# A transformer layer on eight cores: own-token products moved into the loading rounds of x, bias added at eviction, angle doublings on GpSimd

## The chip, the cores and the metric

The kernel runs on the 8 cores of one Trainium2 chip. Each core has TensorE (matmuls, PE in the profile), VectorE (DVE), ScalarE (ACT), GpSimd (POOL) and SyncE (SP, which here only issues DMAs). The metric is the device time of the slowest core in microseconds (us), lower is better. The cores do not exchange data; each works out 128 of the 1024 tokens of the output and recomputes what it needs of the tokens before its own.

## The reference

One layer of a streaming encoder. What matters for the change is the state space branch (the function for `_s5`) and the forget gates:

```python
z = x @ w_in + b_in
fq, fk, fv, ff, su, cq, ck, cv, g_fox, g_ssm, g_ca = jnp.split(z, ...)
cum = jnp.cumsum(jax.nn.log_sigmoid(ff), axis=1)        # forgetting attention
...
dt = jnp.exp(log_dt)[:, None]
mag = jnp.exp(lr * dt)
ar, ai = mag * jnp.cos(li * dt), mag * jnp.sin(li * dt)  # lr, li: rates of the states
gr = ((ar - 1.0) * lr + ai * li) / den                   # scales the input matrices b_re, b_im
xr = einsum('bsgc,gpc->bsgp', su, bbr)                   # input of each state
h[s] = (ar + i ai) * h[s-1] + (xr + i xi)                # complex scan over all tokens
y = Re(C h) + d * su
```

After it come three attention and projection stages, a cross attention to 256 memory tokens and a gated feed-forward network, each with a layer norm. The change touches only the start: the projections `su` and `ff`, and the tables of the scan.

## The kernel before

**Tokens and pieces.** A core sees x as 1026 columns: 896 tokens before its own (`PRIOR`, seven blocks of 128, `NPB`), and 130 own columns (`OWN`). The 1024 channels are 8 rounds k of 128 (`KD`). Weights come as slots of 1 MB, two pieces each; slots 0 and 1 are the 512 columns of `su`, 2 and 3 those of `fk`, then `fv`, `ck`, `cv`.

**Split products.** A product that needs float32 accuracy over many tokens is done as three faster ones: ScalarE copies x and the weights to a rounded high part (`XH`, `WH`), VectorE subtracts it for the low part (`XL`, `WL`), TensorE multiplies high by high, high by low and low by high. Own tokens go straight in float32 from `XRAW` and `RAW` (two instructions in the trace for one matmul).

**The start on TensorE** (`pe_first`). It multiplies ones by ones 12 times (L555), then for each round k as x and the weights land, 7 high-high, 7 low, 7 low products for the 7 blocks of prior tokens (L560) in 7 PSUM banks. Then `pe_su_bias` adds the bias of `su` with two more matmuls of one row each per block (L547), 32 matmuls make the forget logits (L571), and `pe_own` makes the own-token inputs in four blocks of 8 matmuls (L584). With slot 1 the seven blocks of the other half of `su` follow (`pe_block`, 24 products each, L601, and again two for the bias), then eight transposes (L1621), the first five blocks of `fk` (L609) and transposes of the table `TT` (L1633) that VectorE has made (`phases`, `table_rows`).

**The other engines at the start.** ScalarE splits each round's weights and x (L1444, L1445), loads constants of the states, does Exp and Sin, splits slot 1, and copies every block out of PSUM (`act_block`). VectorE makes the low parts (L1807, L1810), the angle of one step (`first_step`), doubles it seven times (`doubled(m)`, L1781 to L1802, ten small operations each), makes the input matrices, the forget sums, and then `phases` (powers of the rotation, L1872 to L1884) and `table_rows` (L1890, L1891). GpSimd clears tiles, issues small loads after round 5 of x has landed, the load of the valid keys and the store of the forget sums. SyncE issues all loads of x and of the weights, in order; slot 1 waits for round 5 of x (`X_AHEAD`).

**What sets the order.** Each engine runs its instructions in the order of the program, and semaphores tie them together. There is no scheduler. Later, the scan (VectorE and GpSimd in turn, L708 to L771) runs beside the blocks of `cv`.

## Time and profile before

| | us |
|---|---|
| median of 3 runs | 600.62 |
| lowest, highest run | 599.16, 600.88 |
| profiled execution, device time | 599.76 |
| its span on the slowest core (core 0) | 597.9 |
| spans of the eight cores | 597.9, 597.0, 594.7, 595.3, 596.0, 595.0, 595.1, 596.3 |
| TensorE busy | 581.5 (97%) |
| VectorE busy | 332.1 (56%) |
| ScalarE busy | 207.7 (35%) |
| GpSimd busy | 91.9 (15%) |

The span runs from the first to the last instruction of a core. A busy TensorE may still run at half its clock, so its busy share has to be read with the granted clock (PEclk; 1.00 is 2.4 GHz, 0.50 is 1.2 GHz). A matmul's duration in the trace overlaps with the next one's; the distance from start to start is what it costs.

### The profile page before, as it was taken

How to read it: one execution, taken by the hardware profiler on the slowest of the kernel's cores; microseconds unless marked ns; L12 is line 12 of the kernel's file. 1: busy time of each engine (PE TensorE's matmuls, PEld its weight loads, DVE VectorE, ACT ScalarE, POOL GpSimd, SP SyncE). 2: the span in 40 equal slices, each digit the busy share in tenths (PEclk: the TensorE clock that was granted, in tenths of full speed). 3: DMA queues.
4: the chain of work that ended last, by engine and by line, in shares of the span. 5: the costliest groups of instructions: out<-in, count | busy, mean ns of one | idle time of the engine just before them, and what ended most of it. 6: DMA issues, size and time to landing. Idle time of an engine off the chain costs nothing.

```text
span 597.9 us, 11825 instructions; the slowest of 8 cores (594.7 to 597.9 us)
## 1 busy us (share of the span) xinstructions
PE 581.5 (97%) x4907; PEld 549.4 (92%) x4907; DVE 332.1 (56%) x907; ACT 207.7 (35%) x423; POOL 91.9 (15%) x159
## 2 busy tenths in 40 slices
PE   6999999999999999999999999999999999999994
PEld 6989988799999999987889999999999999999994
DVE  3779993364888872023651725533613177445894
ACT  3728303221222211234552545141424153114670
POOL 3400000000045663502312440000101000000000
PEclk8999999999999999999999999999999999999998
DMA  8704203010012325599997864999774999999201
GB/s 231 242 7 139 74 1 140 1 71 1 2 71 72 107 76 146 144 292 327 289 337 251 271 206 152 314 329 341 266 254 157 280 335 331 295 306 293 77 1 36
DMA packets 19610, 108.56 MB, mean 182 GB/s; under 512 B 3346, under 2 KB 4914, under 8 KB 8420
## 3 DMA queue, kind: packets, MB, share of 16 engines
q1 hardware_dynamic: 15408, 97.01, 49.3%
q0 software_dynamic: 3568, 10.73, 6.6%
q8 instruction: 39, 0.64, 0.4%
q10 hardware_dynamic: 580, 0.06, 0.1%
q14 instruction: 15, 0.12, 0.1%
HBM read 107.23 MB, written 0.56 MB: 180 GB/s over the span
## 4 chain that ended last, share of the span: by engine, by line
PE 84%; DVE 6%; POOL 5%; issue 2%; DMA 1%; ACT 1%; DVEq 0%; SPq 0%; POOLq 0%
PE PS L521 31%; PE PS L601 12%; PE PS L1697 8%; PE PS L609 8%; PE PS L1210 5%; PE PS L560 4%; PE PS L538 2%; PE PS L822 2%; PE PS L836 2%; DVE YG L726 2%; PE PS L643 1%; DMA RAW<-in_w_slots 1%; PE PS L884 1%; PE PS L584 1%; POOL HHX L770 1%
## 5 line engine op out<-in xcount | busy, mean ns | idle before, releaser
L601 PE MATMUL PS<-WH,XH 128*128 128x256 f32 x280 | 80.0, 286 | 0.0
L521 PE MATMUL PS<-XF,RAW 128*128 128x130 f32 (+1 forms) x704 | 79.0, 275 | 0.0
L521 PEld LDWEIGHTS PS<-XF,RAW 128*128 128x128 f32 x704 | 78.9, 191 | 0.0
L601 PE MATMUL PS<-WL,XH 128*128 128x256 f32 x280 | 78.5, 280 | 0.0
L601 PE MATMUL PS<-WH,XL 128*128 128x256 f32 x280 | 78.5, 280 | 0.0
L521 PE MATMUL PS<-XRES,RAW 128*128 128x130 f32 x512 | 60.0, 276 | 0.0
L521 PEld LDWEIGHTS PS<-XRES,RAW 128*128 128x128 f32 x512 | 58.3, 190 | 1.2 <-issue 1.0
L601 PEld LDWEIGHTS PS<-WH,XH 128*128 128x128 f32 x280 | 52.7, 188 | 2.0 <-ACT VC L622 0.2
L601 PEld LDWEIGHTS PS<-WL,XH 128*128 128x128 f32 x280 | 52.8, 188 | 0.0
L601 PEld LDWEIGHTS PS<-WH,XL 128*128 128x128 f32 x280 | 52.7, 188 | 0.0
L609 PE MATMUL PS<-XH,WH 128*128 128x512 f32 (+1 forms) x128 | 46.7, 365 | 0.0
L609 PE MATMUL PS<-XH,WL 128*128 128x512 f32 (+1 forms) x128 | 46.0, 359 | 0.0
L609 PE MATMUL PS<-XL,WH 128*128 128x512 f32 (+1 forms) x128 | 46.0, 359 | 0.0
L930 DVE CUSTOM_DVE_ANT_0 SB<-PS,MB 128x1024 f32<-128x1024 f32 (+1 forms) x16 | 16.4, 1025 | 33.6 <-PE PS L822 17.2
L500 DVE TENSOR_TENSOR WKL<-RAW,WKH 128x1024 fp32r<-128x1024 f32 x16 | 18.9, 1221 | 20.5 <-ACT WKH L493 20.5
L609 PEld LDWEIGHTS PS<-XH,WH 128*128 128x128 f32 x128 | 24.1, 188 | 3.6 <-issue 0.4
L609 PEld LDWEIGHTS PS<-XH,WL 128*128 128x128 f32 x128 | 24.1, 188 | 2.9
L609 PEld LDWEIGHTS PS<-XL,WH 128*128 128x128 f32 x128 | 24.1, 188 | 2.7
L1248 DVE TENSOR_TENSOR WDL<-RAW,WDH 128x1024 fp32r<-128x1024 f32 (+1 forms) x24 | 25.7, 1128 | 0.0
L1210 PE MATMUL PS<-WDH,HPH 128*128 128x256 f32 x88 | 25.0, 284 | 0.0
L1210 PE MATMUL PS<-WDL,HPH 128*128 128x256 f32 x88 | 24.9, 283 | 0.0
L1210 PE MATMUL PS<-WDH,HPL 128*128 128x256 f32 x88 | 24.9, 283 | 0.0
(385 smaller groups left out, 1228.4 us busy)
## 6 DMA issues: line engine op xcount, KB each, us to landing
RAW<-in_w_slots SPq DMA_DIRECT2D x87, 1024.0 KB, 7.7
XRAW<-in_xT SPq DMA_DIRECT2D x8, 513.0 KB, 8.6
MB<-cum_scratch POOLq DMA_DIRECT2D x8, 512.0 KB, 16.4
MB<-in_rel POOLq DMA_DIRECT2D x8, 320.0 KB, 9.2
RAW<-in_w_slots SPq DMA_DIRECT2D x8, 128.0 KB, 11.6
MRAW<-in_memT POOLq DMA_DIRECT2D x1, 1024.0 KB, 17.9
XRES<-in_x_own POOLq DMA_DIRECT2D x1, 520.0 KB, 9.6
GROW<-in_g_row POOLq DMA_DIRECT2D x1, 512.0 KB, 11.0
```

What stands on the lines that cost most here:

```text
L500: dve.tensor_tensor(WKL[HOME[n]][:, c], RAWS[HOME[n]][:, c], WKH[i % 2][:, c].bitcast(F32), ALU.subtract).then_inc(mem_lo, 1)
L521: mm = pe.matmul(dst[:, f, t], w[:, c0:c0 + P], x[:, k, t], start=(k == 0), stop=(k == nk - 1))
L538: mm = pe.matmul(dst[:, f, :], w[:, c0:c0 + P], cg[:, k, :], start=(k == 0), stop=(k == KD - 1))
L560: pe.matmul(bank(block_bank(b))[:, 0:256], x_[:, k, P * b:P * b + P], w0_slice(w_, k), start=(k == 0 and x_ is xh and w_ is wh), stop=False)
L601: mm = pe.matmul(dst[:, 0:256], x_[:, k, p0:p0 + P], w_(q)[:, w], start=(k == 0 and x_ is xh and w_ is wh), stop=(k == KD - 1 and x_ is xl ...
L609: mm = pe.matmul(dst[:, 0:n], w_(q)[:, w], x_[:, k, p0:p0 + n], start=(k == 0 and i == 0), stop=(k == KD - 1 and i == 2))
L726: sc = dve.tensor_tensor_scan(yg(m), decay, yg(m), SP[:, (21 + m) * ST + j:(21 + m) * ST + j + 1], ALU.mult, ALU.add)
L822: mm = pe.matmul(PS[:, c0:c0 + w], q[r, p, HALO:OWN], keys[r, p, k0 + c:k0 + c + w], start=True, stop=(kind != "fox" or not last))
L930: dve.tensor_tensor_reduce(prob_tile(u)[:, 0:n], PS[:, c0:c0 + n], bias, 1.0, LOWEST, ALU.add, ALU.max, MX[:, b:b + 1]).then_inc(s_sum, 1)
L1210: mm = pe.matmul(dst, hp_tile(x, k), w, start=(k == 0 and i == 0), stop=(k == FF_TILES - 1 and i == 2))
L1248: dve.tensor_tensor(WDL[HOME[q // 2]][:, c0:c0 + w], raw_piece(q)[:, 0:w], WDH[d % WD_RING][:, 0:w].bitcast(F32), ALU.subtract).then_inc(w ...
L1697: mm = pe.matmul(dst[:, f, :], a, b, start=(k == 0 and t == 0), stop=(k == KD - 1 and t == 2))
```

## The change

- The own-token products (`pe_own`) are taken apart by round: two rounds' worth (eight matmuls) stand ahead of the products of rounds 3, 5 and 7, the last two behind round 7. They write to banks 6 and 7, and the forget logits to bank 0. The two pieces of slot 1 are loaded on their own, after rounds 2 and 5 of x.
- The bias of `su` is no longer added by matmuls. Its row is loaded to all partitions (`SUBB`) with a column of flags (`VCOL`), and VectorE evicts each of the 14 blocks of prior tokens with one scalar_tensor_tensor, bias times flag plus PSUM. ScalarE copied them before.
- The seven doublings of the angle go from VectorE to GpSimd, 11 operations each with 6 waits on itself; `phases` waits for the last.
- SyncE, not GpSimd, issues the load of the valid keys and the store of the sums, ahead of the load of slot 4.
- 24 multiplications of ones stand at the start of TensorE, not 12. The rates are waited for in round 1, not 0; small loads go out after round 4, not 5.
- The order on ScalarE and VectorE follows: slot 1 is split in round 5 and after round 7; the splits of slots 2 and 3 stand between the stages of the setup.

```diff
+OWN_ROUND, OWN_LAST = {3: (0, 1), 5: (2, 3), 7: (4, 5)}, (6, 7)
+SECOND_AFTER = (2, 5)
+FF_BANK = 0
...
 def block_bank(j):
     if j < OUTER:
         return j if j < OUTER - 1 else 7
-    return (j - OUTER) % 4 if j < SU_BLOCKS else j % 3
+    if j < U1:
+        return 6 if j < U1 - 1 else 7
+    return 1 + (j - U1) % 4 if j < SU_BLOCKS else j % 3
...
-X_AHEAD = 5
+EXP_STEP, SIN_STEP, STEP_STEP = 3, 14, 21
+X_AHEAD = 4
+DOUBLED_STEPS = 7 * 6
...
-            if h == 0:
+            if n == 1:
+                act.wait_ge(second[h], 16)
...
-        def pe_su_bias(pe, j):
-
-            _, _, a, b = BLOCKS[j]
-            for part in (SUBH, SUBL):
-                mm = pe.matmul(bank(block_bank(j))[:, 0:256], VROWR[:, P * b:P * b + P],
-                               part[:, 256 * a:256 * a + 256], start=False, stop=(part is SUBL))
-            mm.then_inc(blk_done, 1)
...
+        def pe_own(pe, k):
+
+            pe.wait_ge(xraw[k], 32)
+            pe.wait_ge(second[k // 4], 16)
+            for f in range(4):
+                w = raw_piece(2 * (f // 2) + k // 4)
+                c0 = k % 4 * 256 + f % 2 * P
+                col = block_col(OWN0 + f)
+                mm = pe.matmul(bank(block_bank(OWN0 + f))[:, col:col + OWN], w[:, c0:c0 + P],
+                               XRAW[:, k * NX + PRIOR:(k + 1) * NX], start=(k == 0 and f == 0),
+                               stop=(k == KD - 1 and f >= 2))
+                if k == KD - 1:
+                    mm.then_inc(blk_done, 1)
...
-            for _ in range(12):
+            for _ in range(24):
                 pe.matmul(bank(7)[:, 0:P], ONES[:, :], ONES[:, :], start=True, stop=True)
             for k in range(KD):
+                for own in OWN_ROUND.get(k, ()):
+                    pe_own(pe, own)
                 for x_, w_, done in ((xh, wh, x_hi), (xh, wl, w0_lo), (xl, wh, x_lo)):
                     pe.wait_ge(done, k + 1)
                     for b in range(OUTER):
...
-            pe.wait_ge(sub_hi, 2)
-            pe.wait_ge(sub_lo, 1)
-            for j in range(OUTER):
-                pe_su_bias(pe, j)
+                        last = k == KD - 1 and x_ is xl
+                        mm = pe.matmul(bank(block_bank(b))[:, 0:256], x_[:, k, P * b:P * b + P], w0_slice(w_, k),
+                                       start=(k == 0 and x_ is xh and w_ is wh),
+                                       stop=(last and b < OUTER - 1))
+                        if last:
+                            mm.then_inc(blk_done, 1)
+            for own in OWN_LAST:
+                pe_own(pe, own)
             pe.wait_ge(wff_ready, 1)
-            pe.wait_ge(xraw[KD - 1], 32)
+            pe.wait_ge(u_free, 1)
...
+                    mm = pe.matmul(bank(FF_BANK)[FFM * c:FFM * c + FFM, 0:FFT], wf[:, k, :],
+                                   XRAW[:, x0:x0 + FFT], start=(k == 0), stop=(k == KD - 1))
...
-        def pe_own(pe, j):
-
-            s, _, a, _ = BLOCKS[j]
-            if j == OWN0 + 2:
-                pe.wait_ge(raw[HOME[1]], 16)
-            pe.wait_ge(blk_free, bank_before(j) + 1)
-            for k in range(KD):
-                w = raw_piece(2 * s + k // 4)
-                c0 = k % 4 * 256 + a % 2 * P
-                mm = pe.matmul(bank(block_bank(j))[:, 0:OWN], w[:, c0:c0 + P],
-                               XRAW[:, k * NX + PRIOR:(k + 1) * NX], start=(k == 0), stop=(k == KD - 1))
-            mm.then_inc(blk_done, 1)
...
+        def dve_u_block(dve, j):
+
+            _, _, a, b = BLOCKS[j]
+            c = slice(256 * a, 256 * a + 256)
+            dve.wait_ge(blk_done, U1 if j == OUTER - 1 else j + 1)
+            dve.scalar_tensor_tensor(utok[:, b, c], SUBB[:, c], VCOL[:, b:b + 1], bank(block_bank(j))[:, 0:256],
+                                     ALU.mult, ALU.add).then_inc(u_free, 1)
...
-            sp_.wait_ge(xraw[X_AHEAD], 32)
-            for n in range(1, N_SLOTS):
+                if k in SECOND_AFTER:
+                    h = SECOND_AFTER.index(k)
+                    sp_.dma_start(raw_piece(2 + h), w_slots[1][:, h * PC:(h + 1) * PC]).then_inc(second[h], 16)
+            for n in range(2, N_SLOTS):
+                if n == RING:
+                    sp_.wait_ge(ff_done, 1)
+                    sp_.dma_start(VK8[0:8, :], valid_k).then_inc(vk_loaded, 16)
+                    sp_.wait_ge(cum_ready, 1)
+                    sp_.dma_start(cum_scratch, FFE[0:8, :]).then_inc(cum_out, 16)
                 load(n)
...
-            for rows_ in (VROWR, SUBH, SUBL):
-                pool.memset(rows_[:, :].bitcast(F32), 0.0).then_inc(bias_clear, 1)
...
             pool.wait_ge(xraw[X_AHEAD], 32)
+            pool.dma_start(SUBB[:, :], su_bias.partition_broadcast(P)).then_inc(sub_loaded, 16)
+            with nc.allow_non_contiguous_dma("a column of flags per block of tokens"):
+                pool.dma_start(VCOL[:, :], valid_u.rearrange("o (n p) -> p (o n)", p=P)).then_inc(sub_loaded, 16)
             for dst, src in small:
                 pool.dma_start(dst, src).then_inc(params, 16)
-            pool.wait_ge(blk_done, U1)
-            pool.dma_start(VK8[0:8, :], valid_k).then_inc(vk_loaded, 16)
-            pool.wait_ge(cum_ready, 1)
-            pool.dma_start(cum_scratch, FFE[0:8, :]).then_inc(cum_out, 16)
...
+            pool.wait_ge(su, STEP_STEP)
+            for m in range(1, 8):
+                c, s = E(0, m - 1), E(1, m - 1)
+                TT(dt(0), c, c, ALU.mult)
+                TT(dt(1), s, s, ALU.mult)
+                step(TT(dt(2), c, s, ALU.mult))
+                TT(E(0, m), dt(0), dt(1), ALU.subtract)
+                step(TT(E(1, m), dt(2), dt(2), ALU.add))
+                TT(dt(0), E(0, m), E(0, m), ALU.mult)
+                step(TT(dt(1), E(1, m), E(1, m), ALU.mult))
+                step(TT(dt(0), dt(0), dt(1), ALU.add))
+                step(TS(dt(0), dt(0), -0.5, 1.5, ALU.mult, ALU.add))
+                TT(E(0, m), E(0, m), dt(0), ALU.mult)
+                step(TT(E(1, m), E(1, m), dt(0), ALU.mult))
+            assert steps == DOUBLED_STEPS
             for k in range(ST + 1):
...
                 act.dma_start(dst, src).then_inc(rates, 16)
-            act.dma_start(VROW[32:33, :], valid_u).then_inc(sub_loaded, 16)
-            act.dma_start(SUB[32:33, :], su_bias).then_inc(sub_loaded, 16)
-            act.wait_ge(wff_loaded, 16)
-            act.wait_ge(wff_clear, 1)
-            act.activation(wf[:, :, 0:8], v3(WFF, KD, 8), ACT.Copy).then_inc(wff_ready, 1)
...
+                if k == 1:
...
-                elif k == 1:
+                    act.dma_start(WFF[:, :], w_ff).then_inc(wff_loaded, 16)
+                elif k == 2:
...
-            act.wait_ge(sub_loaded, 32)
-            act.wait_ge(bias_clear, 3)
-            act.activation(SUBH[32:33, :], SUB[32:33, :], ACT.Copy).then_inc(sub_hi, 1)
-            act.activation(VROWR[32:33, :], VROW[32:33, :], ACT.Copy).then_inc(sub_hi, 1)
-            for q in range(2, RING):
+                elif k == 5:
+                    split_hi(act, 2)
+            split_hi(act, 3)
+            act.wait_ge(wff_loaded, 16)
+            act.wait_ge(wff_clear, 1)
+            act.activation(wf[:, :, 0:8], v3(WFF, KD, 8), ACT.Copy).then_inc(wff_ready, 1)
+            act.wait_ge(params, 16 * N_SMALL)
+            act.wait_ge(blk_done, U1)
+            for j in range(OWN0, U1):
+                if j == U1 - 1:
+                    act.wait_ge(u_free, OUTER)
+                act_block(act, j)
+            act.wait_ge(ffs, 5)
+            act.activation(FFE[0:8, :], FFE[0:8, :], ACT.Exp, scale=-1.0).then_inc(ffa, 1)
+            act.wait_ge(ffa, 1)
+            act.activation(FFE[0:8, :], FFE[0:8, :], ACT.Ln, bias=DC[0:8, 5:6]).then_inc(ffa, 1)
+            for q in range(RING, RING + 2):
                 split_hi(act, q)
-            for j in range(OWN0):
-                act_block(act, j)
-            act.wait_ge(params, 16 * N_SMALL)
-            for j in range(OWN0, U1):
-                act_block(act, j)
             for t in range(ST):
                 ex = act.activation(MG_[:, t * P:(t + 1) * P], BACKN[:, :], ACT.Exp,
                                     scale=spv(5)[:, t:t + 1])
             ex.then_inc(mags, 1)
-            act.wait_ge(ffs, 5)
-            act.activation(FFE[0:8, :], FFE[0:8, :], ACT.Exp, scale=-1.0).then_inc(ffa, 1)
-            act.wait_ge(ffa, 1)
-            act.activation(FFE[0:8, :], FFE[0:8, :], ACT.Ln, bias=DC[0:8, 5:6]).then_inc(ffa, 1)
+            for q in range(RING + 2, RING + 4):
...
                     first_step()
-                elif k == 6:
-                    doubled(1)
-            dve.wait_ge(sub_hi, 1)
-            dve.wait_ge(bias_clear, 3)
-            TT(SUBL[32:33, :], SUB[32:33, :], SUBH[32:33, :].bitcast(F32), ALU.subtract).then_inc(sub_lo, 1)
-            for q in range(2, RING):
-                split_lo(dve, q)
-            doubled(2)
-            dve.wait_ge(ff_done, 1)
+                    split_lo(dve, 2)
+            dve.wait_ge(sub_loaded, 32)
+            dve_u_block(dve, 0)
+            split_lo(dve, 3)
+            for j in range(1, OUTER):
+                dve_u_block(dve, j)
             dve.wait_ge(params, 16 * N_SMALL)
-            for c in range(S // FFT):
-                TS(FFB[0:8, c * FFT:(c + 1) * FFT], bank(6)[FFM * c:FFM * c + 8, 0:FFT], DC[0:8, 4:5], None,
-                   ALU.add).then_inc(ffs, 1)
-            dve.wait_ge(ffs, 4)
-            STT(FFE[0:8, :], FFB[0:8, :], -1.0, FFB[0:8, :], ALU.mult, ALU.max).then_inc(ffs, 1)
-            for m in range(3, 8):
-                doubled(m)
             link(TS(BC[:, 0:8], BC[:, 0:8], 0.125, None, ALU.mult))
             TS(BC[:, 28:52], BC[:, 28:52], 0.5, None, ALU.mult)
             link(TT(v(14), v(6), E(0, 0), ALU.mult))
@@ -1851,6 +1888,12 @@
             link(TT(v(17), v(14), v(1), ALU.mult))
             link(TT(v(16), v(16), v(17), ALU.subtract))
             link(TT(v(20), v(16), v(18), ALU.mult))
+            dve.wait_ge(ff_done, 1)
+            for c in range(S // FFT):
+                TS(FFB[0:8, c * FFT:(c + 1) * FFT], bank(FF_BANK)[FFM * c:FFM * c + 8, 0:FFT], DC[0:8, 4:5],
+                   None, ALU.add).then_inc(ffs, 1)
+            dve.wait_ge(ffs, 4)
+            STT(FFE[0:8, :], FFB[0:8, :], -1.0, FFB[0:8, :], ALU.mult, ALU.max).then_inc(ffs, 1)
             gb = lambda a: v(a).unsqueeze(2).to_broadcast([P, 16, 16])
             t3 = lambda a: a.rearrange("p (t c) -> p t c", t=16)
...
+                dve_u_block(dve, U1 + c)
...
+                dve.wait_ge(doubled, DOUBLED_STEPS)
                 for m in range(8):
+                    if m == 4:
+                        for j in range(U1 + 5, SU_BLOCKS):
+                            dve_u_block(dve, j)
+                    elif m == 6:
+                        for q in range(RING + 2, RING + 4):
+                            split_lo(dve, q)
...
+                dve_u_block(dve, U1 + 2)
...
-                dve.wait_ge(blk_free, SU_BLOCKS)
+                dve.wait_ge(blk_free, 4)
                 TS(uown[:, :, 0:HALO], uown[:, :, 0:HALO], DC[:, 6:7], None, ALU.mult).then_inc(h0, 1)
 
             forget_sums()
-            for j in range(U1, N_BLOCKS):
+            dve_u_block(dve, U1 + 3)
+            for q in range(RING, RING + 2):
+                split_lo(dve, q)
+            dve_u_block(dve, U1 + 4)
+            dve.wait_ge(cum_out, 16)
+            dve.wait_ge(blk_done, U1)
+            phases()
+            table_rows()
+            for j in range(SU_BLOCKS, N_BLOCKS):
...
-                    if s == 0:
-                        dve.wait_ge(cum_out, 16)
-                        dve.wait_ge(blk_done, U1)
-                        phases()
-                    elif s == 1:
-                        table_rows()
```

TensorE between the products of round 2 and those of round 3. Before, the rounds follow each other; L560 is the products of a round with x in high or low part:

```order
L560 MATMUL PS<-WH,XL 128x256 [waits x_lo]
L560 MATMUL PS<-WH,XL 128x256 x6
L560 MATMUL PS<-WH,XH 128x256 [waits x_hi]
L560 MATMUL PS<-WH,XH 128x256 x6
L560 MATMUL PS<-WL,XH 128x256 [waits w_first_lo]
```

Now (L593 is the same products, L575 the own-token products in float32):

```order
L593 MATMUL PS<-WH,XL 128x256 [waits x_lo]
L593 MATMUL PS<-WH,XL 128x256 x6
L575 MATMUL PS<-XRAW,RAW_104 128x130 [waits w_loaded1,x_loaded0]
L575 MATMUL PS<-XRAW,RAW_104 128x130
L575 MATMUL PS<-XRAW,RAW_105 128x130 x2
L575 MATMUL PS<-XRAW,RAW_104 128x130 [waits w_loaded1,x_loaded1]
L575 MATMUL PS<-XRAW,RAW_104 128x130
L575 MATMUL PS<-XRAW,RAW_105 128x130 x2
L593 MATMUL PS<-WH,XH 128x256 [waits x_hi]
L593 MATMUL PS<-WH,XH 128x256 x6
```

Eight own-token matmuls stand between the rounds, and the first waits for the first piece of slot 1.

VectorE behind the last low part of x. Before (SUBL is the low part of the bias row, L446 the split of slot 1, L1799 on the doublings):

```order
L1810 TENSOR_TENSOR XL<-XRAW,XH 128x1026 [waits x_hi]
L1824 TENSOR_TENSOR SUBL<-SUB,SUBH 1x512 [waits bias_rows_cleared,su_bias_hi]
L446 TENSOR_TENSOR WL<-RAW_107,WH 128x1024 [waits w_hi] x2
L1799 TENSOR_TENSOR SP<-PRM 128x16
L1800 TENSOR_TENSOR SP<-PRM 128x16
```

Now (L656 evicts a block of prior tokens, L464 is the split, L1874 the first scaling behind the doublings before):

```order
L1857 TENSOR_TENSOR XL<-XRAW,XH 128x1026 [waits x_hi]
L656 SCALAR_TENSOR_TENSOR UTOK<-SUBB,VCOL,PS 128x256 [waits block_done,su_bias_loaded]
L464 TENSOR_TENSOR WL<-RAW_105,WH 128x1024 [waits w_hi]
L656 SCALAR_TENSOR_TENSOR UTOK<-SUBB,VCOL,PS 128x256 [waits block_done] x6
L1874 TENSOR_SCALAR BC<-BC 128x8 [waits params_loaded]
```

Seven evictions come in, the doublings go, and the first eviction waits for TensorE to finish block 0.

GpSimd behind its small loads. Before, it went from the last of them to the two DMAs and then to the scan (L759):

```order
L1348 DMA LNC<-in_ln_cols 128x32
L1350 DMA VK_93<-in_valid_k 8x1024 [waits block_done]
L1352 DMA cum_scratch<-FFE 8x1024 [waits cum_ready]
```

Now the doublings stand there, the first of seven alike:

```order
L1382 DMA LNC<-in_ln_cols 128x32
L1398 TENSOR_TENSOR DT<-PRM 128x16 [waits setup_dve]
L1399 TENSOR_TENSOR DT<-PRM 128x16
L1400 TENSOR_TENSOR DT<-PRM 128x16
L1401 TENSOR_TENSOR PRM<-DT 128x16 [waits angle_doubled]
L1402 TENSOR_TENSOR PRM<-DT 128x16
L1403 TENSOR_TENSOR DT<-PRM 128x16 [waits angle_doubled]
L1404 TENSOR_TENSOR DT<-PRM 128x16
L1405 TENSOR_TENSOR DT<-DT 128x16 [waits angle_doubled]
L1406 TENSOR_SCALAR DT<-DT 128x16 [waits angle_doubled]
L1407 TENSOR_TENSOR PRM<-PRM,DT 128x16 [waits angle_doubled]
L1408 TENSOR_TENSOR PRM<-PRM,DT 128x16
```

GpSimd waits for the angle of one step from VectorE (`setup_dve`), then for itself.

## Rows read from the trace of the kernel before

**Rows 1.** Spans and granted clocks of the cores: core 2

```profile
core 2: 594.7 us, clock 0.996
```

**Rows 2.** Chain of work that ended last, core 0: start, us, what

```profile
10.36 22.93 PE PS L560 x168
33.28 1.67 PE PS L547 x14
34.95 3.59 PE PS L571 x64
38.55 7.34 PE PS L584 x64
45.89 2.85 PE PS L601 x24
48.73 0.24 PE PS L547 x2
...
68.37 27.93 PE PS L609 x120
```

**Rows 3.** Timeline of TensorE, core 0: start, us, line [idle before <-releaser]

```profile
1.25 5.30 PE L555 MATMUL PS<-ONES 128*128 128x128 f32 x24 [1.25 <-POOL WF L1325]
10.36 1.86 PE L560 MATMUL PS<-WH,XH 128*128 128x256 f32 x7 [3.80 <-ACT XH L1445]
...
15.00 1.65 PE L560 MATMUL PS<-WH,XH 128*128 128x256 f32 x7
16.49 0.99 PE L560 MATMUL PS<-WL,XH 128*128 128x256 f32 x7
17.32 0.97 PE L560 MATMUL PS<-WH,XL 128*128 128x256 f32 x7
```

**Rows 4.** Timeline of TensorE, core 2, its first round

```profile
8.09 1.10 PE L560 MATMUL PS<-WH,XH 128*128 128x256 f32 x7 [1.54 <-ACT XH L1445]
```

**Rows 5.** Timeline of ScalarE, core 0: split of rounds 4 and 7

```profile
19.48 0.42 ACT L1444 ACTIVATE WH<-RAW 128x256 fp32r<-128x256 f32 x1 [2.87 <-DMA RAW<-in_w_slots]
19.80 1.05 ACT L1445 ACTIVATE XH<-XRAW 128x1026 fp32r<-128x1026 f32 x1
...
24.90 0.40 ACT L1444 ACTIVATE WH<-RAW 128x256 fp32r<-128x256 f32 x1
```

**Rows 6.** Stretches, core 0: PE, PEld, DVE, ACT, POOL busy, PEclk, DMA share, GB/s

```profile
10.00:20.00 10.00, 9.64 (x58) 9.65 (x59) 8.03 (x22) 5.13 (x12) 0.00 (x0) 0.68 0.95 279
```

**Rows 7.** Timeline of VectorE, core 0: where its stages begin, and one eviction-like operation

```profile
38.67 2.01 DVE L1831 TENSOR_SCALAR FFB<-PS,DC 8x256 f32<-8x256 f32 x4 [2.69 <-issue]
...
41.85 0.17 DVE L1799 TENSOR_TENSOR SP<-PRM 128x16 f32<-128x16 f32 x1
...
50.19 0.17 DVE L1837 TENSOR_SCALAR BC<-BC 128x8 f32<-128x8 f32 x1
...
66.00 0.07 DVE L1872 MEMSET VT<- 128x16 f32 x1 [0.22 <-DMA cum_scratch<-FFE]
...
93.22 2.35 DVE L446 TENSOR_TENSOR WL<-RAW,WH 128x1024 fp32r<-128x1024 f32 x2
...
106.90 0.39 DVE L656 TENSOR_TENSOR GT<-PS,BBC 128x224 f32<-128x224 f32 x1 [11.33 <-PE PS L643]
107.20 0.38 DVE L657 TENSOR_TENSOR GT<-PS,BBC 128x224 f32<-128x224 f32 x1
```

**Rows 8.** Groups on GpSimd by shape: count, busy us, mean ns, idle before

```profile
L770 POOL TENSOR_TENSOR HHX<-P 128x130 f32<-128x130 f32 x8 | 6.1, 760 | 11.8 <-DVE P L734 11.8
...
L770 POOL TENSOR_TENSOR HH<-P 128x130 f32<-128x130 f32 x8 | 3.3, 418 | 9.0 <-DVE P L734 9.0
...
L864 POOL COPY PT<-HT 128x16 f32<-128x16 f32 x4 | 0.8, 199 | 18.7 <-PE PS L896 13.1 <-ACT HT L847 5.7
```

**Rows 9.** Timeline of GpSimd, core 0: a wait on itself, and its last small load

```profile
5.38 0.29 POOL L1334 TENSOR_SCALAR_AFFINE_SELECT IDN<-IDN 128x128 f32<-128x128 f32 x1 [0.25 <-POOL CT L1332]
...
27.32 0.54 POOL L1348 DMA_DIRECT2D LNC<-in_ln_cols  x1
```

More of the change, by code:

```diff
@@ L171 @@
 N_BLOCKS = len(BLOCKS)
-SPLIT_AFTER = {FIRST.get(_s + 1, N_BLOCKS) - 1: _s for _s in range(1, NA)}
-SPLIT_AFTER[U1 + 2] = 0
+SPLIT_AFTER = {FIRST.get(_s + 1, N_BLOCKS) - 1: _s for _s in range(2, NA)}
 def block_bank(j):
@@ L178, in block_bank, with block_col, u_blocks @@
         return j if j < OUTER - 1 else 7
-    return (j - OUTER) % 4 if j < SU_BLOCKS else j % 3
+    if j < U1:
+        return 6 if j < U1 - 1 else 7
+    return 1 + (j - U1) % 4 if j < SU_BLOCKS else j % 3
+def block_col(j):
+    f = j - OWN0
+    return 0 if not 0 <= f < 4 else 256 if f == 3 else OWN * f
+def u_blocks(j):
+    return sum(kind == "u" for _, kind, _, _ in BLOCKS[:j])
 def bank_before(j):
@@ L602, in pe_block @@
                                        start=(k == 0 and x_ is xh and w_ is wh),
-                                       stop=(k == KD - 1 and x_ is xl and kind != "u"))
+                                       stop=(k == KD - 1 and x_ is xl))
                 else:
@@ L610, in pe_block @@
                                        start=(k == 0 and i == 0), stop=(k == KD - 1 and i == 2))
-            if kind == "u":
-                pe_su_bias(pe, j)
-            else:
-                mm.then_inc(blk_done, 1)
+            mm.then_inc(blk_done, 1)
         def act_block(act, j):
@@ L619, in act_block @@
             act.wait_ge(blk_done, j + 1)
-            if kind in ("u", "fv", "cv"):
-                dst = {"u": utok, "fv": vf, "cv": vc}[kind][:, b, 256 * a:256 * a + 256]
+            if kind in ("fv", "cv"):
+                dst = {"fv": vf, "cv": vc}[kind][:, b, 256 * a:256 * a + 256]
                 act.activation(dst, src[:, 0:256], ACT.Copy).then_inc(blk_free, 1)
@@ L1610, in _ @@
             pe_first(pe)
-            for j in range(OWN0, U1):
-                pe_own(pe, j)
             for j in range(U1, N_BLOCKS):
@@ L1811, in _ @@
                    ALU.subtract).then_inc(x_lo, 1)
-                if k == 0:
+                if k == 1:
                     rates_in()
```

48 lines of the change are left out of this document (25 added, 23 removed).

## The prediction

> **What bounds the kernel now.** I read the spans of all cores first. Core 0 is the slowest at 597.9 us (the table) and core 2 the fastest at 594.7 [rows 1]. Then the chain that ended last: from 10.36 to 96.3 us it is TensorE without a break, the products of the rounds, the bias, the forget logits, the own tokens, the seven blocks of slot 1 with their bias, then fk [rows 2]. So in the part that the change touches TensorE is the bound, and every microsecond of work taken from it there is taken from the end, as long as nobody else comes late. From the start of slot 1's blocks on, core 0 needs 597.9 - 45.9 = 552.0 us, nearly all of it TensorE; the change touches of that only the 14 bias matmuls and the work of other engines beside it.
>
> The timeline of TensorE shows a second thing. Its first rounds run at half the clock: groups of seven stand 1.49 us apart until 16.49 (15.00 to 16.49), and 0.83 us apart after (16.49 to 17.32) [rows 3]; the stretch from 10 to 20 us has a mean granted clock of 0.68 [rows 6]. Ahead of them lay 12 multiplications of ones until about 6.6 us and then 3.80 us of idling. On core 2 x came sooner, TensorE idled 1.54 us, and its first group took 1.10 us at once, the full clock [rows 4].
>
> **The change, part by part.** I lay out TensorE of core 0 anew, from its own start 10.36.
>
> 1. Full clock from the start. The 24 ones: the first 12 take 5.3 us at half the clock [rows 3]; if the clock is up behind them, as core 2 shows it was by 8.09, the other 12 take half of that, 2.6, and end near 9.1. The idle time ahead of 10.36 is then 1.2 us, less than the 1.54 that core 2 stood. 24 groups at 0.83 are 19.9 us in place of 22.93: 3.0 less [rows 2, 3]. A core that has x at 8.1 starts some 1 us later than before; it is a fast core, so I cost that at nothing.
>
> 2. Bias matmuls gone: 1.67 after the rounds and 7 x 0.24 = 1.68 in slot 1's blocks [rows 2], 3.35 together, all on the path.
>
> 3. Own-token products moved: their 7.34 us [rows 2] stay, no fewer matmuls. What they do is fill. With the full clock TensorE reaches the data: a 0.5 MB piece of slot 1 now lies ahead of round 3, and at 279 GB/s [rows 6] delays it and round 4 by 1.9 us. Round 4 was split from 19.48 to 20.85 [rows 5], now it is ready at 20.85 + 1.9 = 22.7. TensorE would be there at 10.36 + 4 x 2.49 + 1.84 (a quarter of 7.34) = 22.2: idle 0.5. Behind it, round 5 may start at 22.7 + 2.49 + 1.84 = 27.1, round 6 at 29.5, round 7 at 34.1. Round 7's x was being split at 24.90 [rows 5], and with both pieces ahead of it comes up to 3.8 later, near 28.7: 30.1 when split, in time. VectorE has after round 5 the first angle and now half of slot 1's split (1.2, half of 2.35 [rows 7]); I have its low part of round 6 ready some 0.3 us late. Idle in all 0.8. Own products at the end as in the old order would have left these gaps in full.
>
> Sum to slot 1's first block: 10.36 + 19.9 + 7.34 + 3.59 + 0.8 = 42.0, against 45.89. That is 3.9 earlier. With 1.7 of bias in slot 1's blocks: 5.6. I take 5.5.
>
> 4. VectorE. It loses the doublings: five took 50.19 - 41.85 = 8.34 [rows 7], 1.67 each, 11.7 for seven. It gains 14 evictions. None is in the trace; the nearest row reads PSUM and SBUF at 128x224, 0.39 long and 0.30 from start to start [rows 7], so 0.34 to 0.45 each at 256, 5 to 6 us. Is it in time for the table? In the new order it is tied to TensorE from block 0's last product (34.1 + 2 x 0.83 = 35.8). Behind that: eviction and half a split 1.7, six evictions 2.0, forget logits 41.85 - 38.67 = 3.2, the chain, the input matrices, the forget sums and the next split 66.00 - 50.19 = 15.8, seven evictions 2.4, phases, a split and the table 93.22 - 66.00 = 27.2 [rows 7]. The table is ready at 88.1, and phases, 27.2 and two evictions (0.7) ahead of that, start at 60.2. TensorE wants it at 42.0 + 7 x 2.85 + 0.9 + 27.93 = 90.8 [rows 2]. Slack 2.7; before, 96.30 - 93.22 = 3.1. So it costs nothing, but only just.
>
> 5. GpSimd's doublings: 7 x 11 = 77 operations of 16 columns, 42 of them followed by a wait on itself. Not in the trace. From below: the smallest rows are 0.20 (COPY of 16 columns) [rows 8], and the wait is 0.25 [rows 9]; with the operations that do not wait overlapping a little, 77 x 0.17 + 42 x 0.25 = 24 us. From above: a TENSOR_TENSOR of 130 columns takes 0.42 [rows 8], 77 x 0.42 + 10.5 = 43. I take 26, near the lower end, since 16 columns are nearer to the copy's 16. They begin when the small loads are out (27.9 before [rows 9], now two more and one round sooner, about 29). End 55, bounds 53 and 72. Phases want them at about 60. Hidden, with 5 us to spare, and 2.7 more until TensorE feels it.
>
> The first angle comes out of VectorE near 28.6, so that wait is no later. GpSimd has no other work until the scan.
>
> A row bears on sharing too: the same operation of 130 columns takes 418 ns into HH and 760 on average into HHX [rows 8], and what differs there is what VectorE does beside it. The Trainium skill ("SBUF — State Buffer", section "Who interferes with whom") says that a VectorE instruction with two SBUF inputs and a GpSimd instruction that reads SBUF share a port, and the second to come waits for the first to finish. The rows agree in kind. Here it would stretch the doublings, and slow VectorE's own chain as well; that is the second rival below.
>
> 6. SyncE. The load of the valid keys waits for the forget logits, the store for the sums, and slots 4 on are queued behind both. Slot 4 needed VectorE's split of slot 2 anyway, which stands behind the sums in the program: nothing. Slots 2 and 3 go out when the own products are done, 38 in place of 42. ScalarE loses 14 copies; its Exp and Ln for the forget sums stand ahead of the magnitudes now, and the table of 16 magnitudes is wanted only near 83. Nothing.
>
> The sum: 599.76 - 5.5 = 594.3 for an execution like the profiled one. The median of the runs, 600.62, lies 0.86 above it: 595.1. I say 595.0.
>
> **The rivals.**
>
> A. The clock stays down in the first rounds, or data comes late. If the idle time before the first group still drops it, 3.0 is lost again, less the 0.8 of idling that it hides: gain 3.3, time 597.3. For it: core 0 idled 3.80 and began at half the clock [rows 3], core 2 idled 1.54 and did not [rows 4]; 1.2 is on core 2's side, but my 9.1 for the end of the ones may slip. If round 4 or 7 comes 2 us later than I have it, the gain is 3.5. Same region.
>
> B. VectorE becomes the bound, because its operations and GpSimd's wait for one another. (This is the rule of the Trainium skill's page named above.) Between 36 and 55 some 40 of its operations have two SBUF inputs; if each waits for half of a 0.17 us operation with the odds of GpSimd's busy share (about half), it is 40 x 0.04 = 1.7 us; if each waits for a full one, 6.8. Slack 2.7, so TensorE loses 0 to 4.1: 595 to 599; I take 597. Against it: beside GpSimd's sums in the scan VectorE's operations keep their length.
>
> C. Slower than before: GpSimd's doublings take as long as its operations of 130 columns, and more. They end at 72, phases start 12 late, the table is 12 - 2.7 = 9.3 late at TensorE, and all of it is on the path: 600.6 - 5.5 + 9.3 = 604.4. It decides from an end at 62.7 on; at 68.2 the gain is gone. That needs 0.37 us per operation beside the waits, twice my price.
>
> D. It saves only the bias: the own products wait on pieces that come late, and TensorE idles as much as the clock gives back. Gain 3.35, time 597.3, as A.
>
> **How the numbers follow.** Forecast 0.64 (593.0 to 596.5), A and D 0.16, B 0.12, C 0.08 (three quarters of it slower than before by over 0.3%). 0.3% is 1.8 us, about what a measurement of this kernel can tell from no change. Faster by more than that, below 598.8: 0.64 + 0.16 + two thirds of B, 0.88. Within: the rest of B and a quarter of C, 0.06. Slower: 0.06. Range 592.8 to 598.3: its lower end is the forecast at the profiled execution's own level with no idling (594.3 - 0.8 = 593.5) and a first x that comes 0.7 sooner, its upper end takes in A, D and most of B.
>
> **What the profile of the changed kernel would show.** Step 1: groups of seven 0.83 apart from the first on all cores. Step 2: no one-row matmuls, blocks of slot 1 2.85 apart. Step 3: slot 1's first block at 42 on core 0, idling under 1.5 us between rounds. Step 4: the table finished ahead of TensorE's transposes, no wait there. Step 5: GpSimd's last doubling before 60. The rest after 96 us unchanged and shifted. I am wrong if TensorE waits for the table, if the first groups still stand 1.49 apart, or if a wait appears at the first block of fk.

## The result, and the profile after

The changed kernel takes 596.8 us (median; the undisturbed runs lie between 596.26 and 598.07), beside 600.62 of the kernel before: ratio 0.9947, 95% interval 0.9928 to 0.9966. In a second comparison, beside the last experiments, it stood at 596.66 beside 599.43, ratio 0.9964 (0.9945 to 0.9983). Single executions, of the kernel before too, take 3 to 14% longer with some cores at a lower granted clock (one of the five here, 679.67 us at 0.81 to 0.84); the medians in this text are over all executions, the ratios over the undisturbed ones, and where the two disagree the ratio counts. So it is faster, by 2.2 to 3.2 us in the two ratios; 5.5 were forecast. The time lies in the range (592.8 to 598.3), 1.8 us above the forecast of 595.0 and just outside the 593.0 to 596.5 that were given a chance of 0.64. What follows looks for the missing 2 to 3 us.

First the spans of the cores, the slowest and the fastest.

```profile
core 2: 596.3 us, clock 0.994
...
core 4: 592.1 us, clock 0.998
```

The cores now lie 4.2 us apart, 3.2 before. The chain of work that ended last, on core 2 (start, length, what):

```profile
8.00 13.38 DMA RAW<-in_w_slots
22.82 6.76 PE PS L593 x42
...
42.39 3.59 PE PS L605 x64
45.98 20.08 PE PS L622 x168
66.93 27.96 PE PS L630 x120
```

Before, this chain was TensorE from 10.36 on [rows 2]. Now a transfer stands in it until 21.4: up to round 3 the slowest core is bound by the arrival of x. Behind it slot 1's blocks take 20.08 for seven, 2.87 each and nothing for the bias. And they start at 45.98, as late as before (45.89) on a slowest core, not at 42.0. TensorE's timeline of the same core shows why (start, length, idle before it in brackets):

```profile
1.25 7.79 PE L585 MATMUL PS<-ONES 128*128 128x128 f32 x48 [1.25 <-POOL WF L1358]
9.73 1.10 PE L593 MATMUL PS<-WH,XH 128*128 128x256 f32 x7 [0.68 <-ACT XH L1496]
...
13.30 1.09 PE L593 MATMUL PS<-WH,XH 128*128 128x256 f32 x7 [0.80 <-ACT XH L1496]
...
16.32 1.09 PE L593 MATMUL PS<-WH,XH 128*128 128x256 f32 x7 [0.31 <-ACT XH L1496]
...
18.90 1.95 PE L575 MATMUL PS<-XRAW,RAW 128*128 128x130 f32 x16
22.82 1.81 PE L593 MATMUL PS<-WH,XH 128*128 128x256 f32 x7 [1.96 <-ACT XH L1496]
24.42 1.70 PE L593 MATMUL PS<-WL,XH 128*128 128x256 f32 x7
25.92 1.18 PE L593 MATMUL PS<-WH,XL 128*128 128x256 f32 x7
```

The reader is to see three things. The 24 ones end at 9.0 (forecast 9.1), and the first group takes 1.10, the full clock, where core 0 took 1.86 before [rows 3]. Then TensorE waits for x in rounds 1, 2 and 3, 3.07 us in all where 0.8 were forecast, the last 1.96 in spite of two own-token products put ahead of round 3. And behind that wait two groups run 1.60 and 1.50 apart, at half the clock, which costs 1.4 more.

The full clock from the first group on holds on seven of the eight cores. On core 0 TensorE idles 2.20 us ahead of its first group, and then two groups are again 1.49 us apart, which the prediction had named as a sign of being wrong:

```profile
10.67 1.24 PE L593 MATMUL PS<-WH,XH 128*128 128x256 f32 x7 [2.20 <-ACT XH L1496]
11.71 1.70 PE L593 MATMUL PS<-WL,XH 128*128 128x256 f32 x7
13.20 1.70 PE L593 MATMUL PS<-WH,XL 128*128 128x256 f32 x7
```

The fastest core:

```profile
12.89 1.09 PE L593 MATMUL PS<-WH,XH 128*128 128x256 f32 x7 [1.40 <-ACT XH L1496]
...
20.01 1.10 PE L593 MATMUL PS<-WH,XH 128*128 128x256 f32 x7
...
41.79 0.39 PE L622 MATMUL PS<-WH,XH 128*128 128x256 f32 x1
```

One wait, no wait at round 3, slot 1 at 41.8. That is beside the 42.0 of the prediction, but by luck: this core starts its first group at 8.74, where the sum began at 10.36, so by the sum it would have reached slot 1 at 40.4. It waits 1.40 ahead of round 1, where the sum had nothing. From slot 1's first block to the end core 2 needs 596.3 - 45.9 = 550.4, core 4 592.1 - 41.8 = 550.3. All of the spread arises ahead of slot 1.

ScalarE's timeline on core 2 gives the arrival of x in rounds 2, 3 and 7:

```profile
14.89 0.42 ACT L1495 ACTIVATE WH<-RAW 128x256 fp32r<-128x256 f32 x1 [1.54 <-DMA RAW<-in_w_slots]
...
21.40 0.42 ACT L1495 ACTIVATE WH<-RAW 128x256 fp32r<-128x256 f32 x1 [4.93 <-DMA RAW<-in_w_slots]
...
32.59 0.42 ACT L1495 ACTIVATE WH<-RAW 128x256 fp32r<-128x256 f32 x1 [1.16 <-DMA RAW<-in_w_slots]
```

Round 7 is split at 32.59; before it was 24.90 on core 0 [rows 5], and 28.7 was my forecast. The stretch in which rounds 1 and 2 lie, and that behind the wait (PE, PEld, DVE, ACT, POOL busy, PEclk, DMA share, GB/s), with the clock that answers to [rows 6]:

```profile
10.00:20.00 10.00, 8.90 (x73) 8.49 (x73) 5.56 (x14) 3.05 (x7) 0.00 (x0) 1.00 0.88 243
22.00:26.00 4.00, 3.19 (x15) 3.19 (x16) 3.37 (x9) 2.98 (x4) 1.96 (x3) 0.61 0.89 296
```

VectorE's evictions on core 2, one and then six in a row, and the start of the phases on core 0:

```profile
40.01 0.48 DVE L656 SCALAR_TENSOR_TENSOR UTOK<-SUBB,VCOL,PS 128x256 f32<-128x256 f32 x1 [4.79 <-PE PS L593]
...
41.55 2.43 DVE L656 SCALAR_TENSOR_TENSOR UTOK<-SUBB,VCOL,PS 128x256 f32<-128x256 f32 x6
```

```profile
64.04 0.19 DVE L1931 TENSOR_TENSOR DBL<-VT,PRM 128x16 f32<-128x16 f32 x1 [0.51 <-POOL PRM L1408]
```

An eviction costs 0.40 from start to start, inside the 0.34 to 0.45 of the prediction. On core 0 the phases wait 0.51 for GpSimd. GpSimd's timeline on core 4, a usual doubling operation and the last three:

```profile
44.23 0.22 POOL L1404 TENSOR_TENSOR DT<-PRM 128x16 f32<-128x16 f32 x1
...
54.29 2.24 POOL L1406 TENSOR_SCALAR DT<-DT 128x16 f32<-128x16 f32 x1
56.61 3.92 POOL L1407 TENSOR_TENSOR PRM<-PRM,DT 128x16 f32<-128x16 f32 x1
60.48 0.22 POOL L1408 TENSOR_TENSOR PRM<-PRM,DT 128x16 f32<-128x16 f32 x1
```

Most take 0.22; single ones beside long operations of VectorE take up to 3.92. The doublings end at 60.7 on this core and between 53.8 and 64.0 on the eight; forecast was 55.

### The profile page after: what moved, and what is told of

Same layout as the page of the kernel before. It is cut to its first block, busy times and chain, and to the rows that moved or that the text cites. A ratio compares the mean times of both kernels' runs of the same rounds, so it can differ in the third digit from the quotient of the medians.

```text
span 596.3 us, 11831 instructions; the slowest of 8 cores (592.1 to 596.3 us)
## 1 busy us (share of the span) xinstructions
PE 580.2 (97%) x4903; PEld 547.4 (92%) x4903; DVE 328.5 (55%) x850; ACT 203.2 (34%) x408; POOL 113.9 (19%) x233
## 4 chain that ended last, share of the span: by engine, by line
PE 82%; DVE 6%; POOL 5%; DMA 2%; issue 2%; ACT 1%; SPq 1%; DVEq 0%; POOLq 0%
PE PS L539 32%; PE PS L622 12%; PE PS L1752 8%; PE PS L630 8%; PE PS L1236 5%; PE PS L556 2%; PE PS L593 2%; DMA RAW<-in_w_slots 2%; PE PS L848 2%; PE PS L862 2%; DVE YG L752 2%; PE PS L669 1%; PE PS L910 1%; POOL HHX L796 1%; POOL HHX L797 1%
## 5 line engine op out<-in xcount | busy, mean ns | idle before, releaser
L785 POOL TENSOR_TENSOR YG<-T 128x130 f32<-128x130 f32 x16 | 7.5, 467 | 111.8 <-DVE T L737 111.7
L1236 PE MATMUL PS<-WDL,HPH 128*128 128x256 f32 x88 | 24.9, 283 | 0.0
```

The source lines that it names most:

```text
L1236: mm = pe.matmul(dst, hp_tile(x, k), w, start=(k == 0 and i == 0), stop=(k == FF_TILES - 1 and i == 2))
```

## The experiments

The theory at their start: x comes late behind what is now loaded ahead of it and beside it, TensorE idles, and the warm-up's gain goes into that idling. Against it stood that the warm-up, the bias or the own-token products are worth something else than I had priced, or that VectorE and GpSimd hold one another up.

**12 ones in the changed kernel.**

```
-            for _ in range(24):
+            for _ in range(12):
```

> The changed kernel with 12 multiplications of ones ahead of the first group, as the kernel before had, in place of 24. The prediction's step 1 (the warm-up alone is worth 3.0 us, TensorE is the bound in the rounds): 596.8 + 3.0 = 599.8 us, with the first six or seven groups 1.49 us apart. Theory now held (in the rounds TensorE waits for x, which comes 4 to 6.5 us later from round 3 on behind slot 1's first piece): what a slow start loses is mostly taken out of the idle time ahead of round 3 (1.96 us beside own products on the slowest core), so 597.0 to 598.3 us, round 3's first group at the same time as now (22.8 on the slowest core).

Measured: 598.26 beside 600.18 of the kernel before, ratio 0.9969 (0.9954 to 0.9984). That is 0.5 to 2.2 thousandths, 0.3 to 1.3 us, slower than the changed kernel in its two runs, and the intervals overlap. Not 3.0.

**24 ones in the kernel before.**

> The kernel before with 24 multiplications of ones in place of 12, nothing else. Prediction's step 1 as priced (3.0 us on the slowest core): 597.2 to 597.6 us. Theory now held (TensorE at full clock catches up with x, split at 19.5 for round 4 on core 0, and gives about 1 of the 3 us back as idling): 598.6 us. If the clock falls all the same ahead of the first group: 600.2 us.

Measured: 600.08 beside 599.28, ratio 1.0006 (0.9995 to 1.0016). The first step of the prediction, made alone, brings nothing, where the theory had left 2 of the 3 us. In the profile the clock is there and x is not. TensorE of core 3, the slowest:

```profile
9.27 1.10 PE L560 MATMUL PS<-WH,XH 128*128 128x256 f32 x7
...
14.04 1.11 PE L560 MATMUL PS<-WH,XH 128*128 128x256 f32 x7 [1.99 <-ACT XH L1445]
```

Six of its eight cores stand ahead of round 1 for 0.6 to 2.0 us, and slot 1 starts at 45.2 on the slowest, 45.6 before. On core 0 the rounds themselves did become shorter: they end at 31.3, 33.1 before. That profile has another slowest core, which x of round 1 reached late. And the cores that have x early now stand behind the ones: the earliest first group is at 8.48, 7.21 before, and the mean of slot 1's start over the eight cores is 44.1, 43.6 before (one execution each).

**The kernel before without the bias.** Only the one-row matmuls are gone; the bias of the prior tokens' inputs is left out.

```
-            for j in range(OUTER):
-                pe_su_bias(pe, j)
...
-            if kind == "u":
-                pe_su_bias(pe, j)
-            else:
-                mm.then_inc(blk_done, 1)
+            mm.then_inc(blk_done, 1)
```

> The kernel before without the 28 one-row matmuls that add the bias (the bias of the SSM inputs of prior tokens is left out; its loads and splits stay). Prediction's step 2: 3.35 us less, 596.8 to 597.3 us, with slot 1's blocks 2.85 us long and slot 1's first block 1.7 us sooner. If the table is late then (slack 3.1 us before): 0.2 us of it is lost. Rival (the bias matmuls cover an idle time of TensorE, so only those in slot 1's blocks count): 598.5 us.

Measured: 595.75 beside 599.28, ratio 0.9944 (0.9932 to 0.9956), 3.4 us less. This is step 2 as priced, 3.35, and it is as much as the whole change brings. By the ratios the other parts of the change together bring nothing; they take 0.2 to 1.2 us of it back, within the uncertainty.

**Own-token products all behind round 7.**

```
-OWN_ROUND, OWN_LAST = {3: (0, 1), 5: (2, 3), 7: (4, 5)}, (6, 7)
+OWN_ROUND, OWN_LAST = {}, range(8)
```

> The changed kernel with the own-token products all behind round 7; the loads of slot 1's pieces stay where they are (behind x of rounds 2 and 5). Theory now held (late x): TensorE waits for round 3 until 22.8 and for round 7 until about 34.0, then 2.5 of round 7, 7.34 of own products and 3.6 of forget logits give slot 1's first block at 47.5 in place of 45.9 on the slowest core: 596.8 + 1.6 = 598.4 us. Rival (the fill is worth nothing, as nothing is idle): 596.8 us. Rival (it is worth all of the six products that now stand in rounds, 5.5 us): 602 us.

Measured: 602.23 beside 600.18, ratio 1.0023 (1.0008 to 1.0038), so 3.5 to 4.6 us slower than the changed kernel, more than the theory's 1.6. TensorE of core 4, its slowest, at rounds 3 and 6:

```profile
20.00 1.73 PE L593 MATMUL PS<-WH,XH 128*128 128x256 f32 x7 [1.90 <-ACT XH L1496]
...
31.06 1.09 PE L593 MATMUL PS<-WH,XH 128*128 128x256 f32 x7 [1.82 <-ACT XH L1496]
```

Without the products the wait at round 3 stands open on all eight cores (1.2 to 2.7 us) and that at round 6 on five (1.4 to 3.1), and on two cores, this one among them, the first is followed by half the clock (1.73 for the group). The fill is worth about 4 us, once the pieces are loaded early.

**Both pieces behind the last x, own-token products behind round 7.**

```
-SECOND_AFTER = (2, 5)
+SECOND_AFTER = (7, 7)
```

> The changed kernel with both pieces of slot 1 loaded behind the last x, all own-token products behind round 7, and slot 1's first half split behind round 7. Theory now held (slot 1's first piece delays x from round 3 on): x is split as early as in the kernel before (round 7 near 24.9), TensorE idles about 1 us in the rounds, the pieces are there at about 28, and slot 1's first block starts near 42 on the slowest core in place of 45.9: 593.0 to 594.0 us. Rival (x is late for another reason, as a lower rate of the transfers on this chip, or a clock that falls): 596.8 us or, with no fill in the rounds, 598 to 599 us.

Measured: 597.57 beside 600.18, ratio 0.9957 (0.9942 to 0.9971): as fast as the changed kernel. Rounds 3 to 5 are in time again (round 3 split between 13.5 and 17.4 on the eight cores, 17.1 to 21.4 in the changed kernel), but round 7 is not. ScalarE on core 7:

```profile
30.48 0.42 ACT L1494 ACTIVATE WH<-RAW 128x256 fp32r<-128x256 f32 x1 [3.74 <-DMA RAW<-in_w_slots]
```

At 20 to 28 us GpSimd's small loads, 0.95 MB with the bias row spread over 128 partitions, share the transfer engines (busy 0.99 there) with x of rounds 6 and 7. So my theory had named one of two causes; the next two runs try the second.

**The small loads behind x as well,** once with the pieces last and once with the changed kernel's early pieces:

```
-            pool.wait_ge(xraw[X_AHEAD], 32)
-            pool.dma_start(SUBB[:, :], ...
+            sp_.dma_start(SUBB[:, :], ...        (SyncE, behind the pieces; the flags and the 11 small ones too)
```

> As the kernel with both pieces of slot 1 and all own-token products behind the last x, and besides the bias row, the flags and the eleven small loads (about 0.95 MB) are issued by SyncE behind the pieces, not by GpSimd once x of round 4 has landed. Theory now held (everything that is loaded ahead of or beside the last x makes x late, the pieces from round 3 on, the small loads in rounds 6 and 7, which are still split at 28 to 30 with the pieces moved alone): x of round 7 is split by about 26 on all cores, TensorE idles only ahead of the first two rounds, slot 1's first block starts at 41 to 42 on all cores (42.4 to 45.3 with the pieces moved alone): 593.5 us. GpSimd's doublings start some 3 us sooner, as it issues nothing. Rival (x of rounds 6 and 7 is late because eight cores read at their common limit, whatever is loaded beside it): 597 us as with the pieces moved alone.

> The changed kernel with the bias row, the flags and the small loads issued by SyncE behind the last x; the pieces of slot 1 stay behind x of rounds 2 and 5 and the own-token products in rounds 3, 5 and 7. Theory now held: rounds 3 to 5 as late as in the changed kernel (x split at 20 to 21 for round 3), rounds 6 and 7 some 3 us sooner (27 and 29.5 in place of 30 and 32.6), slot 1's first block on the slowest core 1 to 2 us sooner than 45.9: 595.3 us. Rival (only the first piece matters): 596.8 us.

Measured: 595.47 beside 599.28, ratio 0.9940 (0.9928 to 0.9952), with the pieces last; 596.26, ratio 0.9952 (0.9935 to 0.9969), with early pieces (slot 1 at 43.7 on the slowest core, 2.2 sooner than 45.9). The second time lies between the theory's 595.3 and the rival's 596.8 and decides nothing by itself; its profile does, as the split of round 7 begins between 26.0 and 29.7 on the eight cores, between 31.2 and 33.2 in the changed kernel. With everything behind x the split of its last round begins by 26.2 on all eight cores, as expected, here on core 0:

```profile
25.85 0.42 ACT L1494 ACTIVATE WH<-RAW 128x256 fp32r<-128x256 f32 x1 [0.30 <-DMA RAW<-in_w_slots]
```

Slot 1 starts at 39.5 to 42.9, where 41 to 42 was expected on all cores, and 593.5 was still missed by 2. What idling is left are waits of up to 1.5 us for x itself, most of them ahead of rounds 0, 1 and 4; no run here shows what would shorten them. This is, together with the next one, the fastest version found that still adds the bias. Against the changed kernel it gains 0.4 to 1.4 us by the ratios, within the uncertainty.

**The same with 12 ones.**

> Everything but x and slot 0 is loaded by SyncE behind the last x, own-token products behind round 7, as in the variant with 24 multiplications of ones (ratio 0.994), but with 12 of them. If the arrival of x sets the rounds on the slowest core, as the kernel before with 24 ones suggests (0 us gained), the time stays within 0.5 us of that variant. If the full clock from the first group is worth what the prediction's step 1 says once nothing delays x, it is 2 to 3 us slower.

Measured: 595.70 beside 599.43, ratio 0.9937 (0.9924 to 0.9950). Nothing measurable is lost by going back to 12 ones, though in its profile the first groups of core 4 run at half the clock:

```profile
10.31 1.86 PE L593 MATMUL PS<-WH,XH 128*128 128x256 f32 x7 [3.87 <-ACT XH L1495]
11.97 1.70 PE L593 MATMUL PS<-WL,XH 128*128 128x256 f32 x7
```

and slot 1 starts 1.1 us later on the slowest core than with 24 (44.0 to 42.9). That is one execution each; the medians do not carry it.

**Doublings back on VectorE.** They stand where the kernel before had them, one behind round 6, one behind the first evictions, five behind the forget logits' evictions.

```
+            for m in range(3, 8):
+                angle(m)
```

> The changed kernel with the doublings back on VectorE, placed as in the kernel before (one behind round 6, one behind the first evictions, five behind the input matrices' rates), and none on GpSimd. Prediction's step 4 (VectorE's chain has 1.9 us of slack in this trace, and a doubling takes 1.67 us): six of seven lie on it, 10.0 - 1.9 = 8.1 us late at TensorE, 604.9 us, with a wait of TensorE for the table. If VectorE's chain is now slowed by GpSimd's small operations beside it, some 2 to 4 us of that come back: 601 to 603 us. If VectorE has room: 596.8 us.

Measured: 605.71 beside 600.18, ratio 1.0096 (1.0071 to 1.0122), 8 to 9 us slower than the changed kernel. The size is that of step 4, the place is not. TensorE of core 6:

```profile
61.84 0.58 PE L622 MATMUL PS<-WH,XH 128*128 128x256 f32 x1 [5.58 <-DVE UTOK L656]
62.22 0.41 PE L622 MATMUL PS<-WL,XH 128*128 128x256 f32 x1
```

It waits 5.6 us in slot 1, for a bank whose eviction is queued on VectorE behind the five doublings, runs at half the clock for a while behind that (0.21 from start to start in place of 0.12), and then finds the table 0.2 late.

**No doublings.** GpSimd's 77 operations and VectorE's wait for them are left out, and with them the seven doubled angles, in whose columns constants stand.

> The changed kernel without GpSimd's 77 doubling operations and without VectorE's wait for them; the seven doubled angles are left out (constants stand in their columns). Prediction's steps 4 and 5 (hidden): 596.8 us, no change over 0.5 us. VectorE's phases start up to 1 us sooner on fast cores (60.8 now, with GpSimd's last doubling at 60.7). Rival B (operations of the two engines wait for one another and VectorE's chain is near the bound): VectorE's chain from its first eviction to the phases is 2 us or more shorter, and if it had been on the path, up to 2 us are gained.

Measured: 596.23 beside 599.43, ratio 0.9941 (0.9926 to 0.9957); the changed kernel beside it had 0.9964, and the intervals overlap. What its profile tells sharply is VectorE's chain from first eviction to phases. On core 0:

```profile
36.99 0.48 DVE L656 SCALAR_TENSOR_TENSOR UTOK<-SUBB,VCOL,PS 128x256 f32<-128x256 f32 x1 [2.87 <-PE PS L593]
...
61.65 0.19 DVE L1918 TENSOR_TENSOR DBL<-VT,PRM 128x16 f32<-128x16 f32 x1
```

24.66 us, and 24.65 to 24.67 on all eight cores. In the changed kernel it is 24.9 to 25.3. So beside GpSimd VectorE loses 0.2 to 0.7 us there, up to 0.5 of it the wait for the last doubling. The slack of 1.8 us covers that.

**GpSimd's work doubled:** ahead of each of the 77 operations one more of 16 columns into a scratch tile.

```
+                TT(DX[:, 0:16], c, s, ALU.mult)
                 TT(dt(0), c, c, ALU.mult)
```

> The changed kernel with one extra multiplication of 16 columns into a scratch tile ahead of each of GpSimd's 77 doubling operations (same results). At 0.17 to 0.25 us each that is 13 to 19 us more, so the doublings end at 72 to 78 in place of 58 to 61. Prediction's rival C (its price once an end passes 62.7): phases start 9 us late on the slowest core and 15 late on the fastest, less 1.9 of slack at TensorE: 596.8 + 8 to 12 = 605 to 609 us. If the table had much more slack than 2 us: 597 to 600 us.

Measured: 613.52 beside 599.43, ratio 1.0235 (1.0213 to 1.0257), 16 to 17 us above the changed kernel. The doublings end at 75 to 83, and what TensorE of core 1 waited for is (us in total, times, longest):

```profile
PE PS L631 <- DVE UTOK L657: 7.6, 1, 7.6
PE PS L1700 <- DVE TT L1955: 3.1, 1, 3.1
```

Rival C is real, with an earlier first victim than I had named: fk's blocks wait for a bank whose eviction stands inside the phases. Each wait is followed by a stretch at half the clock (granted clock 0.66 at 90 to 95 us and again at 110 to 115), which I had left out of the 8 to 12.

**The changed kernel beside these.**

> The changed kernel once more, unaltered, beside the next three on one chip, so that differences of half a microsecond to the variants can be told. As before: 3.2 us less than the kernel before (ratio 0.9947), 596 to 597 us.

Measured: as said above, ratio 0.9964. Its slowest core, 7, waits 3.10 us for x of round 6.

## Why the prediction was right, and where it was not

Sign and range held, and the forecast was 1.8 us below the median. The sum behind it did not hold: of 5.5 us it gained 2.2 to 3.2, about the bias alone. The time fell into the range because its upper end had been drawn to take in rivals A and D, and that part of the hit is luck. By its steps:

1. Full clock from the start, -3.0: **this is the step that failed.** The mechanism is there (ones until 9.0, first group at full clock), the price is not: alone it is worth 0 (ratio 1.0006), in the changed kernel 0.3 to 1.3, with all loads behind x 0. My price took the time that 24 groups need on core 0. It did not ask when x of round 1 is there: in the kernel before with 24 ones TensorE of the slowest core comes to round 1 early and waits 1.99, and in the changed kernel six cores wait there for 0.3 to 3.4. And "a core that has x at 8.1 starts 1 us later, costed at nothing" held no longer once the slowest core is another one in each execution. How the 3 us divide between this wait, the later start of the early cores and VectorE's low parts of rounds 6 and 7 was not measured apart.
2. Bias matmuls, -3.35: right, 3.4 measured alone.
3. Own-token products: that they fill gaps is right and worth about 4 us; the idle time was mis-sized, 0.8 forecast, 3.1 on core 2 with 1.4 of half clock behind it. I had delayed x by the pieces alone, at 279 GB/s. The rate was 243 on core 2 between 10 and 20 us, and the small loads, which now carry a 256 KB row and start a round sooner, push rounds 6 and 7 by another 3 us or so. Early pieces make the gaps that the products then fill: with both at the end the time is the same.
4. VectorE: right in size. Phases at 60.9 on core 4 (60.2 forecast for slot 1 at 42.0), table at 88.8 (88.1), slack 1.8 (2.7), and 1.5 to 1.9 on the eight cores. Without the move of the doublings the change would have lost 8 to 9 us more.
5. GpSimd: 26 forecast, 25 to 33 measured; it ends at 53.8 to 64.0 (55), and on five cores its last operation starts within 0.5 us of the phases. Hidden, with nothing to spare.
6. SyncE, ScalarE: nothing, as forecast; the rest behind slot 1's start is 550.3 to 550.4, forecast 552.0 - 1.7 = 550.3.

Rival D, that the change saves only the bias, gave 597.3 and a gain of 3.35; that is what happened, and I held it and A at 0.16 together. Its reason was half right: TensorE idles as much as the clock gives back, but in the changed kernel's profile no own-token product waits for a piece on any core. What comes late is x, as A had it.

Rival B is seen on GpSimd's side: its operations of 0.22 take 2.24 and 3.92 while VectorE runs its long scan, the addition behind it, an eviction and the split of slot 2. On VectorE it is 0.2 to 0.7 us where I had a loss at TensorE of 0 to 4.1. Against this rival I had said that VectorE's operations keep their length beside GpSimd's sums. They nearly do: in the trace of the kernel before a pair of its scans takes 1.10 beside two additions of GpSimd and 0.87 with GpSimd idle.

```profile
170.42 1.10 DVE L726 TENSOR_TENSOR_SCAN YG<-SP,YG 128x130 f32<-128x130 f32 x2 [0.17 <-POOL HH L771]
...
176.46 0.87 DVE L726 TENSOR_TENSOR_SCAN YG<-SP,YG 128x130 f32<-128x130 f32 x2 [0.98 <-POOL HHX L771]
```

The Trainium skill ("SBUF — State Buffer", section "Who interferes with whom") has the second to come wait for the first to finish; by that, VectorE's operations of 1 to 2 us hold a small one of GpSimd up far more than the other way round. The trace agrees in this direction, but not in the length: the operation that starts at 56.61 ends at 60.5, behind four VectorE instructions in a row (56.55 to 60.43), and not behind the first of them at 57.8. Why it did not come in between is not shown.

## What to carry to other kernels

A faster start of an engine is worth only what its next input allows: before pricing a clock or a warm-up, lay the arrival of every later input beside the engine's new times, on the core where it comes latest. In these runs a load that is moved ahead of others, or merely beside them, is paid by whoever comes behind it on the same transfer engines; count the small ones by their bytes. And where a chain on another engine has 2 us of slack, look for every buffer whose release is queued on that chain; the wait shows at the first of them, not at the result.
